# A hybrid encoder layer on eight cores: residual additions and late gain products on VectorE instead of GpSimd, with the late gain rows loaded behind the attention

**Profile.** How to read it: one execution, slowest core, us unless ns; L and a number is a source line. 1 busy time by engine, 2 the same in 40 slices (tenths; PEclk the granted TensorE clock), 3 DMA queues, 4 the chain that set the end, 5 groups by cost and what they waited for, 6 DMA issues and landing times.

```text
span 1094.2 us, 13529 instructions; the slowest of 8 cores (1078.0 to 1094.2 us)
## 1 busy us (share of the span) xinstructions
PE 1037.8 (95%) x4781; PEld 858.7 (78%) x4781; DVE 818.6 (75%) x1061; ACT 549.8 (50%) x851; POOL 226.8 (21%) x175
## 2 busy tenths in 40 slices
PE   5889999999999999999999999898899998979996
PEld 4668888888888888888888878886687787768885
DVE  6867666766766776668788797959959639998787
ACT  6633333333333333345444565743548637676675
POOL 3502202212220221120000120643336203030000
PEclk9899999999999999999999999999899999998887
DMA  7024243323424342689786747691345598999990
GB/s 230 4 68 135 68 118 113 120 78 101 127 83 110 107 125 78 187 242 308 249 244 189 211 121 228 177 279 58 84 136 148 146 307 245 319 279 317 325 302 20
DMA packets 128179, 185.63 MB, mean 170 GB/s; under 512 B 8842, under 2 KB 65216, under 8 KB 128112
## 3 DMA queue, kind: packets, MB, share of 16 engines
q1 hardware_dynamic: 119664, 154.50, 47.8%
q0 software_dynamic: 8448, 30.27, 8.4%
HBM read 159.83 MB, written 24.90 MB: 169 GB/s over the span
## 4 chain that ended last, share of the span: by engine, by line
PE 75%; DVE 16%; DMA 3%; issue 3%; ACT 2%; POOL 0%; SPq 0%; DVEq 0%; ACTq 0%
PE acc L449 24%; PE acc L450 23%; PE acc L451 23%; DVE w_lo L435 4%; DMA w_raw<-w_in 2%; DVE item_lo L860 2%; DVE keys L1546 2%; DVE yacc L1242 1%; PE acc L1703 1%; PE acc L1697 1%; PE acc L2222 1%; DMA w_raw<-u_dram 1%; DMA x_in<-x 1%; ACT w_hi L431 1%; PE acc L752 1%
## 5 line engine op out<-in xcount | busy, mean ns | idle before, releaser
L435 DVE TENSOR_TENSOR w_lo<-w_raw,w_hi 128x1024 fp32r<-128x1024 f32 x134 | 179.5, 1357 | 50.7 <-ACT w_hi L431 50.1
L431 ACT ACTIVATE w_hi<-w_raw 128x1024 fp32r<-128x1024 f32 x150 | 156.7, 1057 | 83.5 <-PE acc L451 67.8
L449 PE MATMUL acc<-S_hi,item_hi 128*128 128x512 f32 x352 | 137.8, 391 | 0.2 <-DVE S_lo L677 0.2
L450 PE MATMUL acc<-S_lo,item_hi 128*128 128x512 f32 x352 | 137.4, 390 | 0.0
L451 PE MATMUL acc<-S_hi,item_lo 128*128 128x512 f32 x352 | 137.2, 390 | 0.0
L449 PE MATMUL acc<-item_hi 128*128 128x512 f32 x308 | 120.5, 391 | 0.8 <-DVE item_lo L860 0.8
L860 DVE TENSOR_TENSOR item_lo<-item_f,item_hi 128x512 fp32r<-128x512 f32 x88 | 75.9, 862 | 59.2 <-ACT item_hi L845 59.2
L451 PE MATMUL acc<-item_hi,item_lo 128*128 128x512 f32 x308 | 119.9, 389 | 0.0
L450 PE MATMUL acc<-item_lo,item_hi 128*128 128x512 f32 x308 | 119.8, 389 | 0.0
L449 PE MATMUL acc<-A_hi,item_hi 128*128 128x512 f32 x264 | 104.8, 397 | 5.5 <-ACT p_x L985 3.8
L860 DVE TENSOR_TENSOR item_lo<-down_raw,item_hi 128x512 fp32r<-128x512 f32 x110 | 86.4, 807 | 26.5 <-ACT item_hi L845 26.2
(11 more groups left out here) (362 smaller groups left out, 2159.5 us busy)
## 6 DMA issues: line engine op xcount, KB each, us to landing
w_raw<-ffn_w SPq DMA_DIRECT2D x66, 512.0 KB, 10.5
w_raw<-w_in SPq DMA_DIRECT2D x46, 512.0 KB, 6.2
quarter<-ffn_w SPq DMA_DIRECT2D x88, 256.0 KB, 3.8
down_raw<-ffn_w SPq DMA_DIRECT2D x88, 256.0 KB, 6.0
down_raw<-hid_dram SPq DMA_DIRECT2D x77, 256.0 KB, 4.9
hid_dram<-hid_sum POOLq DMA_DIRECT2D x11, 1024.0 KB, 5.6
hid_dram<-hid_f POOLq DMA_DIRECT2D x11, 512.0 KB, 3.2
x_in<-x SPq DMA_DIRECT2D x8, 512.0 KB, 9.7
```

The source lines that it names most:

```text
L431: nc.scalar.activation(w_hi[:, b % SPLIT, :], w_raw[raw_slot(b)][:, :], ACT.Copy).then_inc(whi_ready, 1)
L435: nc.vector.tensor_tensor(w_lo[:, b % SPLIT, :], w_raw[raw_slot(b)][:, :], w_hi[:, b % SPLIT, :].bitcast(F32), ALU.subtract).then_inc(wlo_ ...
L449: nc.tensor.matmul(acc, a_hi, b_hi, start=first, stop=False, skip_group_check=more)
L450: nc.tensor.matmul(acc, a_hi, b_lo, start=False, stop=False, skip_group_check=more)
```

**Starting point.**

| | before |
|---|---|
| time, median of 3 (lowest to highest) | 1092.66 us (1090.91 to 1182.05) |
| the profiled execution's own time; its span on the slowest core (core 0) | 1096.11 us; 1094.2 us |
| spans of cores 0 to 7 | 1094.2, 1092.3, 1078.0, 1087.5, 1087.0, 1083.0, 1088.5, 1081.4 us |
| mean granted clock of cores 0 and 1; of cores 2 to 7 | 0.968, 0.972; 0.983 to 0.991 |
| busy of core 0: PE, DVE, ACT, POOL | 1037.8 (95%), 818.6 (75%), 549.8 (50%), 226.8 us (21%) |
| core 0, 600 to 720 us | PE 114.40 busy, DVE 102.10, POOL 30.74, clock 0.99, DMA share 0.66 |
| core 0, 860 to 880 us | PE 20.00, DVE 8.48, DMA share 0.55 |
| core 0, 880 to 920 us | PE 40.00, DVE 23.36, DMA share 0.90 |
| core 0, 920 to 980 us | PE 49.05, DVE 57.73, POOL 16.17, clock 1.00, DMA share 0.96 |
| core 0, 980 to 1060 us | PE 80.00, DVE 66.10, clock 0.81, DMA share 1.00 |
| core 4, 1020 to 1060 us | PE 37.37 of 40, clock 1.00, DMA share 1.00 |
| five gain rows | issued on POOL's queue at 902.9 to 905.0 us, 5.5 to 15.6 us to landing |

**Reference program.**

```python
h += 0.5 * rms_norm(swiglu(rms_norm(h, ffn1_norm_pre), ffn1_w1, ffn1_w2), ffn1_norm_post)
mix = token_mixer(rms_norm(h, mix_norm_pre), w_in, ...)   # windowed attention + two-way mLSTM, gated, @ w_out
h += rms_norm(mix, mix_norm_post)
h += 0.5 * rms_norm(swiglu(rms_norm(h, ffn2_norm_pre), ffn2_w1, ffn2_w2), ffn2_norm_post)
gate = sigmoid(rms_norm(h, ple_norm_pre) @ w_ple_gate)
h += rms_norm((p @ w_ple_proj) * gate, ple_norm_post)
# rms_norm(x, g) = x * rsqrt(mean(x * x) + 1e-6) * g ; x is (1024, 1024), float32
```

**Patch.** The eight additions of `x` move from POOL to DVE, between its norms (`mix_add`), and ACT's roots and copies are reordered to fit. In the late part the five gain rows are loaded when the attention's output has been turned (`ot_done`) and no longer when the mLSTM's weighted values are done. POOL makes its first three products right behind that load, two of the first norm and the pair of the second; the other late products go to DVE as halves of 512 columns, inside the second feed-forward block. The tiles move to other places, and two more raw slots (`RAW_LAST`) come into the ring from the middle of the mLSTM branch's weights on.

```diff
-RAW, RAW_MORE, B_MORE = 5, 8, B_UT
+RAW, RAW_MORE, RAW_LAST = 5, 8, 2
+B_MORE, B_LAST = B_UT, B_WM + 4
...
         def raw_slot(b):
-            return b % RAW if b < B_MORE else (b - B_MORE) % (RAW + RAW_MORE)
+
+            if b < B_MORE:
+                return b % RAW
+            if b < B_LAST:
+                return (b - B_MORE) % (RAW + RAW_MORE)
+            n = (b - B_LAST) % (RAW + RAW_MORE + RAW_LAST)
+            return RAW + RAW_MORE + n if n < RAW_LAST else (B_LAST - B_MORE + n - RAW_LAST) % (RAW + RAW_MORE)
...
+        def mix_add(dve, i):
+            dve.wait_ge(*staged_in(i))
+            dve.wait_ge(post_made, i + 1)
+            nc.vector.tensor_tensor(staged(i), staged(i), yacc[:, ORDER[i], :], ALU.add).then_inc(h_made, 1)
+
...
-            for i in range(NB):
-                pool.wait_ge(*staged_in(i))
-                pool.wait_ge(post_made, i + 1)
-                nc.gpsimd.tensor_tensor(staged(i), staged(i), yacc[:, ORDER[i], :], ALU.add).then_inc(h_made, 1)
-                if i == 3:
-
-                    pool.wait_ge(*step_done(STEPS - 1))
-                    nc.gpsimd.memset(q_st[:, :, :, :], 0.0).then_inc(qst_zero, 1)
+            pool.wait_ge(*step_done(STEPS - 1))
+            nc.gpsimd.memset(q_st[:, :, :, :], 0.0).then_inc(qst_zero, 1)
...
-        def own_gains_pool(pool, n):
-
-            nc.gpsimd.tensor_tensor(u_own[:, :], h_own[:, :], gains[2 * n + 1][:, :], ALU.mult).then_inc(pre_ready, 1)
-            pool.wait_ge(pre_ready, 2 * n + 1)
-            nc.gpsimd.tensor_tensor(gains[2 * n + 1][:, :], gains[2 * n + 1][:, :], gains[2 * n][:, :], ALU.mult
+        def own_gains_pool(pool):
+            nc.gpsimd.tensor_tensor(u_own[:, :], h_own[:, :], gains[1][:, :], ALU.mult).then_inc(pre_ready, 1)
+            pool.wait_ge(pre_ready, 1)
+            nc.gpsimd.tensor_tensor(gains[1][:, :], gains[1][:, :], gains[0][:, :], ALU.mult).then_inc(pre_ready, 1)
+            nc.gpsimd.tensor_tensor(gain_pair[:, :], gains[3][:, :], gains[2][:, :], ALU.mult).then_inc(pre_ready, 1)
+
+        def ple_lin_gain_dve(dve, part):
+
+            dve.wait_ge(lin_left, 1)
+            dve.wait_ge(own_gains, 16 * 5)
+            nc.vector.tensor_tensor(gains[4][:, half(part)], ple_lin[:, half(part)], gains[4][:, half(part)], ALU.mult
+                                    ).then_inc(gained, 1)
+
+        def own_pre_dve(dve, part):
+
+            dve.wait_ge(nres, 2)
+            dve.wait_ge(pre_ready, 3 + part)
+            nc.vector.tensor_tensor(u_own[:, half(part)], h_own[:, half(part)], gains[3][:, half(part)], ALU.mult
                                     ).then_inc(pre_ready, 1)
...
                 gated(j)
+                if j in (1, 2):
+                    ple_lin_gain_dve(dve, j - 1)
+                elif j in (3, 4):
+                    own_pre_dve(dve, j - 3)
...
-            pool.wait_ge(*consumed(B_UT + KD - 1))
+            pool.wait_ge(ot_done, 1)
             for n, name in enumerate(("mix_norm_post", "ffn2_norm_pre", "ffn2_norm_post", "ple_norm_pre",
                                       "ple_norm_post")):
                 pool.dma_start(gains[n][:, :], row(name)).then_inc(own_gains, 16)
 
-            pool.wait_ge(*consumed(B_WV + KD - 1))
             pool.wait_ge(own_gains, 16 * 5)
-            own_gains_pool(pool, 0)
+            own_gains_pool(pool)
             for b in POOL_LO_MERGE:
                 split_lo_pool(pool, b)
-
-            pool.wait_ge(lin_left, 1)
-            nc.gpsimd.tensor_tensor(ple_lin_gain[:, :], ple_lin[:, :], gains[4][:, :], ALU.mult).then_inc(gained, 1)
-            pool.wait_ge(nres, 2)
-            own_gains_pool(pool, 1)
-
-            pool.wait_ge(psig_done, 2)
-            pool.wait_ge(gained, 2)
-            nc.gpsimd.tensor_tensor(ple_prod_gain[:, half(1)], ple_sig[:, half(1)], ple_lin_gain[:, half(1)], ALU.mult
-                                    ).then_inc(gained, 1)
...
+                elif b >= B_LAST and not raw_users(b):
+
+                    load(sp, b, [consumed(B_UT + KD - 1)])
...
@@ VectorE, first block to mixer @@
             post_norm(dve, 4)
             post_norm(dve, 5)
             splits(B_KV + 1)
+            mix_add(dve, 4)
+            mix_add(dve, 5)
             post_norm(dve, 6)
-            post_norm(dve, 7)
             splits(B_MQ)
             pre_norm(dve, 4)
             pre_norm(dve, 5)
+            splits(B_MQ + 1)
+            post_norm(dve, 7)
+            mix_add(dve, 6)
+            mix_add(dve, 7)
             splits(B_MQ + 2)
             pre_norm(dve, 6)
+            splits(B_MQ + 3)
             pre_norm(dve, 7)
```

More of the change, by code:

```diff
@@ L224, in build @@
         w_raw = [at(f"w_raw{n}", kb, [P, 1024]) for n, kb in enumerate((184, 192, 196, 200, 188))] + \
-                [at(f"w_raw{RAW + n}", kb, [P, 1024]) for n, kb in enumerate((108, 112, 116, 120, 124, 132, 140, 144))]
+                [at(f"w_raw{RAW + n}", kb, [P, 1024]) for n, kb in enumerate((108, 112, 116, 120, 124, 132, 140, 144, 60, 64))]
         ident = at("ident", 204, [P, P])
@@ L300, in build @@
         mg_lo = at("mg_lo", 56, [P, KD, P], F32R)
-        gains = [at(f"gain{n}", 60 + 4 * n, [P, D]) for n in range(5)]
+        gains = [at(f"gain{n}", kb, [P, D]) for n, kb in enumerate((68, 72, 76, 104, 100))]
         y_tok = at("y_tok", 0, [P, D])
-        u_own = at("u_own", 4, [P, D])
+        u_own = at("u_own", 96, [P, D])
         o2_hi = at("o2_hi", 8, [P, KD, P], F32R)
@@ L310, in build @@
         diag = at("diag", 48, [P, P])
[L311 to L315, removed]
+        p_in = at("p_in", 150, [P, PLE])
+        pt_hi = at("pt_hi", 28, [P, PLE // P, P], F32R)
+        pt_lo = at("pt_lo", 29, [P, PLE // P, P], F32R)
+        ple_lin = at("ple_lin", 80, [P, D])
+        gain_pair = at("gain_pair", 128, [P, D])
         ple_prod_gain = at("ple_prod_gain", 32, [P, D])
@@ L369, in build @@
         raw_loaded = [sem(f"raw_loaded{n}") for n in range(RAW + RAW_MORE)]
+        gain_in, x_again4 = (sem(x) for x in ("gain_in", "x_again4"))
+        raw_loaded += [gain_in, x_again4]
         whi_ready, wlo_ready, wlo_pool, block_done = (
@@ L419, in raw_in @@
             before = 0
-            if slot:
+            if slot >= RAW + RAW_MORE:
+                before = 1
+            elif slot:
                 before = len(DOWN_LOADS[slot - RAW if slot >= RAW else NB + slot % 4::DOWN_RAW]) + (slot >= RAW)
@@ L470, in sems @@
             return [sem(x) for x in text.split()]
-        x_loaded = raw_loaded[RAW:]
-        ident_zero, ident_ready, eps_ready, gain_in, identr_ready = sems(
-            "ident_zero ident_ready eps_ready gain_in identr_ready")
+        x_loaded = raw_loaded[RAW:RAW + RAW_MORE]
+        ident_zero, ident_ready, eps_ready, identr_ready = sems(
+            "ident_zero ident_ready eps_ready identr_ready")
         sq0_done, root0_done, inv0_done, u0_made, turned0, uhi0, ulo0 = sems(
@@ L483, in build @@
         quarter_in = [sem(f"quarter_in{n}") for n in range(4)]
-        x_again = quarter_in + [sem("x_again4")]
+        x_again = quarter_in + [x_again4]
         (gains_in, vecs_in, small_in, tables_in, sq_done, root_done, inv_done, post_made, h_made, u_made, spilled,
@@ L1149, in ffn1_dve @@
                 for what, i in MIX_DVE.get(step, ()):
-                    {"post": post_norm, "pre": pre_norm, "rest": mix_rest, "split": split_lo}[what](dve, i)
+                    {"post": post_norm, "add": mix_add, "pre": pre_norm, "rest": mix_rest, "split": split_lo}[what](dve, i)
             return lambda: down_out(PRODUCTS - 1)
@@ L1189, in build @@
                    74: (("split", 0),), 75: (("keep", 2),), 76: (("keep", 3), ("split", 1))}
-        MIX_DVE = {59: (("post", 0),), 60: (("post", 1),), 62: (("pre", 0),), 63: (("pre", 1),), 65: (("post", 2),),
-                   66: (("post", 3),), 70: (("pre", 2),), 71: (("pre", 3),), 72: (("rest", 0),), 73: (("rest", 1),),
+        MIX_DVE = {59: (("post", 0),), 60: (("add", 0), ("post", 1)), 61: (("add", 1),), 62: (("pre", 0),),
+                   63: (("pre", 1),), 65: (("post", 2),), 66: (("add", 2), ("post", 3)), 67: (("add", 3),), 70: (("pre", 2),), 71: (("pre", 3),), 72: (("rest", 0),), 73: (("rest", 1),),
                    75: (("split", 0),), 76: (("rest", 2), ("rest", 3), ("split", 1))}
@@ L1195, in build @@
                    (5, 1), (6, 1), (7, 1)]
-        INVERSES = [(0, 0), (1, 0), (0, 1), (1, 1), (2, 0), (3, 0), (2, 1), (3, 1), (4, 0), (5, 0), (6, 0), (7, 0), (4, 1),
-                    (5, 1), (6, 1), (7, 1)]
+        INVERSES = [(0, 0), (1, 0), (0, 1), (1, 1), (2, 0), (3, 0), (2, 1), (3, 1), (4, 0), (5, 0), (6, 0), (4, 1), (5, 1),
+                    (7, 0), (6, 1), (7, 1)]
         def norm_col(kind, i, second):
@@ L2177, in own_left_act @@
                                      late[3][:, half(part)].rearrange("p (k n) -> p k n", n=P), ACT.Copy).then_inc(nhi, 1)
-        def own_gains_pool(pool, n):
```

(40 more changed lines are left out.)

**Outcome.** New time over old: 0.9868, so faster.

The changed kernel takes 1077.58 us (median of 4 runs, 1076.04 to 1078.14); its time is 0.9868 of that of the kernel before, with a 95% interval of 0.9844 to 0.9891, which is 12 to 17 us. In some executions of either kernel one die runs at a lower clock and everything takes some per cent longer; the medians named from here on are over the others, as the intervals are.

The account below looks back on a forecast made before the run. PE was taken to set the time, 1037.8 us busy of a 1094.2 us span, waiting for DVE's splits in two places. 1092.7 - 2.5 (before the mixer) - 8.5 (late stage) = 1081.7, say 1082 us, likely 1073 to 1092 us.

Parts of the forecast that it names:

- the term for the additions: Before the mixer: eight additions moved from POOL to DVE gain about 1 us each; 2.5 of PE's 4.3 us wait saved.
- The main cause: Before the mixer and late, PE waits for DVE's splits; DVE operations stretch beside POOL's, a scaling from 1.28 to 3.53 us.
- The late stage: Splits beside POOL's norm and linear-output products lose 10.4 us of DVE; PE waits 9.4 us there; 8.5 us saved.
- Its caution on DMA: Behind 980 us DMA is at a share of 1.00; PE would wait for weights, so part may be given back.
- The other side: PE's clock falls to 0.81 from 920 to 980 us, DVE's added work delays PE: 1103 us; over 2% slower, chance 0.03.

**Why the prediction came out as it did.**

The change moves eight residual additions and most of the late gain products from GpSimd to VectorE, loads the late gain rows earlier and adds two buffers for weights. Forecast were 1082 us, 11 us less than before, in a range of 1073 to 1092 us; measured were 1077.6 us, a ratio of 0.9868 [0.9844, 0.9891]. Measured apart on one chip, the additions gave 7.2 us and the rest 7.3 us. The direction and the mechanism held; the term for the additions, 2.5 us, was too small by more than half.

**The main cause, right.** VectorE's operations with two inputs in SBUF stood still while GpSimd's read SBUF, on a path on which PE (TensorE) waited for VectorE. The forecast read this from a scaling of 3.53 us beside an addition of 2.40 us, and 1.28 us otherwise. It is shown by a run: four additions on GpSimd that nobody reads, put into the changed kernel, cost 7.6 us (1085.0 against 1077.4 us on one chip) and stretched the same operations to 3.2 to 3.5 us. For the late products the standstills are shown in the stages, and not one by one in the total (below). By the Trainium skill ("SBUF — State Buffer", Who interferes with whom) whoever starts first has the shared ports for its whole instruction. The lengths agree: 3.53 us is 2.40 us, the whole of the addition beside it, and most of the scaling's own 1.28 us; and an addition that started 0.2 us behind a split on VectorE took 3.23 instead of 2.40 us. In the pair of 3.53 and 2.40 us the scaling's record starts 0.03 us ahead of the addition's, so the starts alone do not tell there which of the two had the ports.

**The additions before the mixer, the step that failed.** The forecast said "I take 2.5 of PE's 4.3 us". With the additions alone moved, the kernel before fell from 1091.9 to 1084.7 us: 7.2 us. Two things were left out. The stretch itself got 4.7 us shorter on the median core (96.3 to 91.6 us from the first scaling to the last split of the turned result), though PE's waits of every kind from 600 to 730 us fell by only 3.0 us (6.1 to 3.1 us); why the stretch gave more than the waits is not shown. And some 50 us later PE waited for the convolved keys: 4.6 to 6.2 us on five of eight cores of before, 1.6 us on every core of after and of the kernel with the additions alone moved. Behind it is a further standstill, worth 2 us: on these five cores a weight split on GpSimd ran first, and a subtraction on VectorE ahead of the keys took 3.2 and not 1.22 us. On these cores the path from there to the attention took 101.6 to 106.0 us, in after 101.2 to 101.9 us. What puts GpSimd first there when it also has the additions is open: later spills are a likely way, but the kernel with the spare additions spilled as late and did not show the wait. The term counted only waits for the delayed operation, in the window where it is delayed, and then took about half of them; neither had ground in a row.

**The late stage, right in kind and near in size.** The forecast took 8.5 us of 10.4 us of standstill, as the loads of weights would give some back. On one chip the rest of the change brings the kernel from 1084.7 to 1077.4 us: 7.3 us. From before to after the stages of the median core show 3.4 us at the merge, 4.5 to 5.2 us in the second feed-forward block and 0.8 us in the tail, which the forecast had overlooked: there GpSimd's last product made VectorE's square take 1.63 instead of 0.69 us. Its caution on DMA was well placed. With the products of the second feed-forward block and the last half put back on GpSimd their standstills returned and yet the total stayed (0.9862, in two executions). With GpSimd's three first products held back until the values' projection was done, the time lost at the merge came back in the next block (109.8 instead of 112.7 us). No run put both groups back at once, so how the 7.3 us divide between them and the loads is open.

**The gain rows and the buffers.** The forecast gave them no term of their own. With the rows loaded late and two buffers less the kernel took 1083.1 us, with them early 1079.7 us, both with GpSimd's first products held back: 3.4 us, with intervals that overlap. Part of this is likely not DMA at all: rows that land late (919.4 us) force the products onto the merge (18.0 and not 14.4 us).

**The other side, and the clock.** The slower case, a fall of PE's clock as PE pauses less, did not come: the granted clock of every core was 0.987 or more in the mean in all seven executions behind the medians of after. Nor is the late clock of 0.81 on two cores in the profiled execution of before a part of the difference: in 25 of the 26 executions behind its medians on two chips every core had 0.982 or more in the mean. The median of the slowest core was 1090.0 us there and 1075.5 us for after on the same chip.

**What to carry to other kernels.**

An operation on GpSimd is not free because GpSimd is idle: if it reads SBUF, price it at nearly its own length on VectorE's path (1.9 to 2.3 us for an addition of 2.4 us) wherever VectorE works with two SBUF inputs, and give it work only where VectorE has slack, reads PSUM, or where GpSimd merely writes. Look for it by comparing the lengths of one form of operation: a minimum of 1283 and a maximum of 3532 ns says it at once. A small shift can make two operations meet further on that did not before, and a standstill ahead of a DMA-bound stage can be paid back, so the waits within one window are neither an upper nor a lower bound.

**What the runs showed of the hardware that was not expected.**

- The eight cores end in pairs of one early and one late core. Spans of cores in after:

```profile
core 0: 1062.8 us, clock 0.992
core 1: 1075.0 us, clock 0.989
core 2: 1074.1 us, clock 0.990
core 3: 1064.2 us, clock 0.989
core 4: 1066.0 us, clock 0.991
core 5: 1075.9 us, clock 0.988
core 6: 1072.6 us, clock 0.988
core 7: 1066.0 us, clock 0.991
```

  In each of 0/1, 2/3, 4/5 and 6/7 one core is 7 to 12 us behind, not always the same one. On the early cores of the first three pairs ACT never waited for `w_raw` from `ffn_w` in after, on core 7 for 6.8 us, on the late cores of all four pairs for 9.8 to 13.2 us. The Trainium skill ("HBM Reference", Specifications (TRN2)) says that the two cores of a pair share the bandwidth of their memory domain. The waits fit that, but no run here let one core of a pair run alone. The kernel's time is that of the late cores.
- Two operations cost each other unequally: VectorE's 1.28 us became 3.2 to 3.5 us, GpSimd's 2.40 us became 3.2 to 3.4 us where VectorE was already at work.
- The order of two operations was worth 2 us of VectorE: the same subtraction took 1.22 us when it started 0.7 us ahead of GpSimd's weight split, and 3.24 us when it started 0.7 us behind it.
- Work that nobody reads cost as much as work that was needed: four spare additions took 7.6 us away again, where the whole change is worth 14.5 us on that chip.
